# Triangular inverses of a chunked recurrence by 32x32 blocks, with the value products moved beside the state's

**Profile.** The page is one execution under the profiler, slowest core; times in us unless marked ns, Lnnn a source line. Parts: engine busy times, 40 slices in busy tenths (PEclk is TensorE's granted clock), DMA queues, the critical chain, the costliest instruction groups (busy, mean ns, idle before and its releaser), DMA issues. The chain is left out here.

```text
span 2446.0 us, 50603 instructions
## 1 busy us (share of the span) xinstructions
PE 2352.2 (96%) x21666; PEld 2240.6 (92%) x21666; DVE 1107.6 (45%) x2446; ACT 386.4 (16%) x890; POOL 537.6 (22%) x278
## 2 busy tenths in 40 slices
PE   6999999999999989999888898999999999999997
PEld 5899999999999989888568885999999999999997
DVE  3634443334444365434676665147333444433344
ACT  4100000000000142434621123140000000000003
POOL 2412112212121032101331124313211212122111
PEclk8999999999999999999999999999999999999999
DMA  9232231110111042000310002332111011111102
GB/s 340 78 108 73 86 103 52 34 51 26 43 51 52 26 125 70 27 27 27 134 43 4 5 8 71 106 104 69 52 35 51 17 51 51 51 51 34 51 9 74
DMA packets 160634, 151.22 MB, mean 62 GB/s; under 512 B 21488, under 2 KB 141985, under 8 KB 160088
## 3 DMA queue, kind: packets, MB, share of 16 engines
q1 hardware_dynamic: 159960, 146.75, 19.2%
q10 hardware_dynamic: 144, 2.23, 0.2%
q0 software_dynamic: 384, 0.07, 0.0%
HBM read 137.98 MB, written 11.34 MB: 61 GB/s over the span
## 5 line engine op out<-in xcount | busy, mean ns | idle before, releaser
L487 PE MATMUL bank<-hh,f_up_hi 128*128 128x368 f32 (+1 forms) x2064 | 676.8, 328 | 1.9 <-POOL hl L412 1.0
L489 PE MATMUL bank<-hh,f_up_lo 128*128 128x368 f32 (+1 forms) x2064 | 674.7, 327 | 0.0
L488 PE MATMUL bank<-hl,f_up_hi 128*128 128x368 f32 (+1 forms) x2064 | 674.0, 327 | 0.0
L1224 DVE TENSOR_TENSOR f_prod<-f_silu,bank 128x368 f32<-128x368 f32 x132 | 70.3, 532 | 766.4 <-PE bank L489 760.1
L502 DVE SCALAR_TENSOR_TENSOR x<-bank,mods,x 128x368 f32<-128x368 f32 (+1 forms) x544 | 306.3, 573 | 200.4 <-PE bank L489 187.5
L487 PEld LDWEIGHTS bank<-hh,f_up_hi 128*128 128x128 f32 x2064 | 387.3, 188 | 7.4 <-issue 7.3
L488 PEld LDWEIGHTS bank<-hl,f_up_hi 128*128 128x128 f32 x2064 | 387.4, 188 | 0.0
L489 PEld LDWEIGHTS bank<-hh,f_up_lo 128*128 128x128 f32 x2064 | 387.4, 188 | 0.0
L955 POOL TENSOR_TENSOR f_up_lo<-f_up_raw,f_up_hi 128x2048 fp32r<-128x2048 f32 x44 | 203.3, 4621 | 776.8 <-DVE f_up_hi L1211 776.8
L487 PE MATMUL bank<-f_a_hi,f_dn_hi 128*128 128x368 f32 (+1 forms) x1056 | 346.6, 328 | 0.8 <-DVE f_scratch L505 0.8
L489 PE MATMUL bank<-f_a_hi,f_dn_lo 128*128 128x368 f32 (+1 forms) x1056 | 345.3, 327 | 0.0
(11 more groups left out here) (383 smaller groups left out, 2883.2 us busy)
## 6 DMA issues: line engine op xcount, KB each, us to landing
f_up_raw<-in_ffn_w_gu SPq DMA_DIRECT2D x88, 512.0 KB, 5.0
f_dn_raw<-in_ffn_w_down SPq DMA_DIRECT2D x22, 1024.0 KB, 7.5
ada<-in_w_ada SPq DMA_DIRECT2D x12, 1024.0 KB, 16.2
late<-in_w_ada SPq DMA_DIRECT2D x12, 1024.0 KB, 5.0
w_in_raw<-in_w_in SPq DMA_DIRECT2D x16, 512.0 KB
gates<-in_w_ada SPq DMA_DIRECT2D x8, 1024.0 KB, 5.8
x_in<-in_x_prompt SPq DMA_DIRECT2D x8, 512.0 KB, 8.5
gate<-in_w_ada SPq DMA_DIRECT2D x4, 1024.0 KB, 4.9
```

Of the source, the lines that this page charges most:

```text
L487: pe.matmul(out, wh, rh, start=(n == 0), stop=False)
L488: pe.matmul(out, wh, rl, start=False, stop=False)
L489: ins = pe.matmul(out, wl, rh, start=False, stop=(n == last))
L1224: dve.tensor_tensor(prod[u % 2][:, 0:n], silu[u % 2][:, 0:n], k.psum[2 * (u % 2) + 1][:, 0:n], ALU.mult).then_inc(up_free, 1)
```

**Timings so far.**

| | us |
|---|---|
| median of 3 runs (2446.28 to 2450.88) | 2446.55 |
| span of the profiled execution | 2446.0 |
| loop of the recurrence, about | 1244 to 1450 |

**Computes.**

```python
def wkv7_step(S, inp):
    r, d, k, v, a, b = inp
    sa = jnp.einsum('bhij,bhj->bhi', S, a)
    S = S * d[:, :, None, :] + sa[..., None] * b[:, :, None, :] + v[..., None] * k[:, :, None, :]
    return S, jnp.einsum('bhij,bhj->bhi', S, r)
...
    seq = tuple(t.transpose(1, 0, 2, 3) for t in (rh, dh, kh, vh, -kk, kk * ah))
    S_new, o = lax.scan(wkv7_step, S0.astype(f32), seq)
```

**Change tried.** The inverse is kept as its 32x32 diagonal blocks: t, x and the transpose tt hold 32 columns instead of 64, four blocks on the 128 partitions, and the levels 2 to 16 run as products of 32x32 tiles (`blocks_mm`: 16 products where there were 8). Level 32 becomes two half products that make the off-diagonal block of the transpose; ScalarE copies the diagonal blocks (`diagonal`) and that corner (`corner`) into the 64x64 matrix that the sequence reads. The first transpose is made by a TensorE product with the identity (`turned`) and a ScalarE copy, where GpSimd made it before. The products of keys and values run beside the state's products (`seq_w`, `seq_from_state`, `seq_u`) instead of beside the inverse's. The next Gram products on the same banks wait for `whole`, which the corner's copy sets.

```diff
-LEVELS = (1, 2, 4, 8, 16, 32)
+LEVELS = (1, 2, 4, 8, 16)
+QB = 32
...
@@ -2232,10 +2230,11 @@
             keys_vector(dve)
 
 
-LOCAL_LEVELS = LEVELS[1:]
-LEVEL_STEPS = [f"{s}{m}" for m in LOCAL_LEVELS for s in ("x", "t", "tt") if (s, m) != ("t", LOCAL_LEVELS[-1])]
+BLOCK_LEVELS = LEVELS[1:]
+LOCAL_LEVELS = BLOCK_LEVELS + (QB,)
+LEVEL_STEPS = [f"{s}{m}" for m in BLOCK_LEVELS for s in ("x", "t", "tt")] + [f"x{QB}"]
 LOCAL_LAST = LEVEL_STEPS[-1]
-LOCAL_PE = ["gram_b", "gram_k", "gram_a", "tok"] + LEVEL_STEPS
+LOCAL_PE = ["gram_b", "gram_k", "gram_a", "tok", "x2", "turned"] + LEVEL_STEPS[1:] + [f"tt{QB}"]
 LOCAL_DVE = ["mask_b", "mask_k", "level1"] + LEVEL_STEPS
 SEQ_PE = ["w", "u", "o", "s"]
@@ -2265,11 +2264,10 @@
 
     def __init__(self, k, s, at):
         self.s = s
-        self.t = k.at(f"t{s}", at, [P, PAIRS, HD])
-        self.x = k.at(f"x{s}", at + KB, [P, PAIRS, HD])
+        self.t, self.x, self.tt = (k.at(f"{n}{s}", at + 512 * j, [P, PAIRS, QB]) for j, n in enumerate(("t", "x", "tb")))
         self.bank = [k.psum[2 * s + n] for n in range(2)]
-        self.pe, self.dve, self.tok, self.tt_done = (
-            k.sem(f"local{s}_{n}") for n in ("pe_steps", "dve_steps", "tok_done", "tt_done"))
+        self.pe, self.dve, self.tok, self.tt_done, self.whole = (
+            k.sem(f"local{s}_{n}") for n in ("pe_steps", "dve_steps", "tok_done", "tt_done", "whole_done"))
 
     def x_bank(self, m):
@@ -2292,6 +2290,19 @@
     for m in range(PAIRS):
         for r in HALVES:
             ins = pe.matmul(out[r, m], lhs[r, m], rhs[r, m], start=start and m == 0, stop=stop and m == PAIRS - 1)
+    return ins
+
+
+QUADS = [(slice(QB * q, QB * q + QB), slice(QB * (q % 2), QB * (q % 2) + QB)) for q in range(P // QB)]
+UPPER, LOWER = QUADS[0::2], QUADS[1::2]
+
+
+def blocks_mm(pe, out, lhs, rhs):
+
+    for m in range(PAIRS):
+        for r, cols in QUADS:
+            ins = pe.matmul(out[r, m, 0:QB], lhs[r, m, cols] if lhs.shape[-1] == HD else lhs[r, m], rhs[r, m],
+                            start=(m == 0), stop=(m == PAIRS - 1))
     return ins
 
 
...
@@ -2428,25 +2445,9 @@
                 ins = pool.tensor_tensor(dst[:].rearrange("p m (s t) -> p m s t", t=TSEQ), x.rearrange("p m (s t) -> p m s t", t=TSEQ),
                                          ends, ALU.mult)
             ins.then_inc(ends_done, 1)
-            def folded(name):
-                return k.c(f"{name}_folded").unsqueeze(1).broadcast_to([P, PAIRS, HD])
-
-            def first_inverse(st, c):
-
-                cs = sets[c % 4]
-                pool.wait_ge(st.dve, count(LOCAL_DVE, c // 2, "mask_b"))
-                pool.tensor_tensor(cs.tt[:], cs.mb[:, 0], folded("lev1T"), ALU.mult)
-                pool.drain()
-                pool.tensor_tensor(cs.tt[:], cs.tt[:], folded("ident"), ALU.add).then_inc(st.tt_done, 1)
-
-            for c in range(NCHUNK):
-                first_inverse(streams[c % 2], c)
-                m = (c - 3) // 2
-                if c % 2 and 0 <= m < PAIRS:
-
-                    pool.wait_ge(state_done, 2 * m + 1)
-                    pool.tensor_tensor(k.bon[:, m], k.bon[:, m], k.u[:, 8 + m], ALU.mult).then_inc(bonus_full, 1)
-            first_inverse(streams[0], SAMPLE_CHUNK)
+            for m in range(PAIRS):
+                pool.wait_ge(state_done, 2 * m + 1)
+                pool.tensor_tensor(k.bon[:, m], k.bon[:, m], k.u[:, 8 + m], ALU.mult).then_inc(bonus_full, 1)
@@ -2495,12 +2496,13 @@
         @block.tensor
         def _(pe):
             ident = k.c("ident")
+            block_eye = in_blocks("ident_block")
             eye = k.c("ident_folded").unsqueeze(1).broadcast_to([P, PAIRS, HD])
 
             def grams(st, c):
                 n = c // 2
                 if n >= 1:
-                    pe.wait_ge(st.dve, count(LOCAL_DVE, n - 1, LOCAL_LAST))
+                    pe.wait_ge(st.whole, n)
                 b, kk = b_of(c), k_of(c)
                 ar = a_and_r[:, :, 0:PAIRS, HD * c:HD * c + HD].rearrange("p g m j -> p m g j")
@@ -2539,54 +2541,70 @@
                 if c:
                     pe.wait_ge(seq_act, count(SEQ_ACT, c - 1, "o"))
 
-            def x_step(st, c, m, cross=None):
+            def x_step(st, c, m):
                 n = c // 2
                 pe.wait_ge(st.dve, count(LOCAL_DVE, n, "level1" if m == 2 else f"t{m // 2}"))
-                out, lhs, rhs = half(st.x_bank(m), 0), sets[c % 4].mb[:, 0], st.t[:]
-                if cross is None:
-                    ins = heads_mm(pe, out, lhs, rhs)
-                else:
-                    ins = heads_both(pe, (out, lhs, rhs, True, True), cross)
-                ins.then_inc(st.pe, 1)
+                blocks_mm(pe, half(st.x_bank(m), 0), sets[c % 4].mb[:, 0], st.t[:]).then_inc(st.pe, 1)
+
+            def turned(st, c):
+
+                n = c // 2
+                pe.wait_ge(st.tok, n + 1)
+                blocks_mm(pe, half(st.bank[1], 0), st.t[:], block_eye).then_inc(st.pe, 1)
 
             def t_step(st, c, m):
                 n = c // 2
                 pe.wait_ge(st.dve, count(LOCAL_DVE, n, f"x{m}"))
                 if m == 2:
-                    pe.wait_ge(st.tok, n + 1)
                     pe.wait_ge(st.tt_done, n + 1)
-                heads_mm(pe, half(st.t_bank(m), 1), sets[c % 4].tt[:], st.x[:]).then_inc(st.pe, 1)
-
-            def tt_step(st, c, m, cross=None):
-                if m == LOCAL_LEVELS[-1]:
-                    pe.wait_ge(st.dve, count(LOCAL_DVE, c // 2, f"x{m}"))
-                out, lhs, rhs = half(st.x_bank(m), 0), st.x[:], sets[c % 4].tt[:]
-                if cross is None:
-                    ins = heads_mm(pe, out, lhs, rhs)
-                else:
-                    ins = heads_both(pe, (out, lhs, rhs, True, True), cross)
+                blocks_mm(pe, half(st.t_bank(m), 1), st.tt[:], st.x[:]).then_inc(st.pe, 1)
+
+            def tt_step(st, c, m):
+                blocks_mm(pe, half(st.x_bank(m), 0), st.x[:], st.tt[:]).then_inc(st.pe, 1)
+
+            def x_last(st, c):
+
+                pe.wait_ge(st.dve, count(LOCAL_DVE, c // 2, f"t{BLOCK_LEVELS[-1]}"))
+                out, lhs = half(st.x_bank(QB), 0), sets[c % 4].mb[:, 0]
+                for m in range(PAIRS):
+                    for (upper, _), (lower, cols) in zip(UPPER, LOWER):
+                        ins = pe.matmul(out[lower, m, 0:QB], lhs[upper, m, cols], st.t[upper, m], start=(m == 0), stop=(m == PAIRS - 1))
                 ins.then_inc(st.pe, 1)
 
-            def seq_w(c, cross=None):
-
-                cs, st = sets[c % 4], streams[c % 2]
+            def tt_last(st, c):
+
+                pe.wait_ge(st.dve, count(LOCAL_DVE, c // 2, LOCAL_LAST))
+                out = half(st.x_bank(QB), 0)
+                for m in range(PAIRS):
+                    for (upper, _), (lower, _) in zip(UPPER, LOWER):
+                        ins = pe.matmul(out[upper, m, 0:QB], st.x[lower, m], st.tt[lower, m], start=(m == 0), stop=(m == PAIRS - 1))
+                ins.then_inc(st.pe, 1)
+
+            def seq_w(c):
+
+                st = streams[c % 2]
                 if c == 0:
                     pe.wait_ge(state_zero, 2)
                 else:
                     pe.wait_ge(state_done, c)
                 pe.wait_ge(st.dve, count(LOCAL_DVE, c // 2, LOCAL_LAST))
                 pe.wait_ge(w_begun, c + 1)
-                if cross is None:
-                    ins = heads_mm(pe, w_ps, a_of(c), state[:], False, True)
-                else:
-                    ins = heads_both(pe, (w_ps, a_of(c), state[:], False, True), cross)
-                ins.then_inc(seq_pe, 1)
+                o_free(c)
+                heads_both(pe, (w_ps, a_of(c), state[:], False, True), value_o(c)).then_inc(seq_pe, 1)
+
+            def seq_from_state(c):
+
                 pe.wait_ge(o_begun, c + 1)
-                heads_mm(pe, o_ps, state[:], r_of(c), False, False)
+                heads_both(pe, (o_ps, state[:], r_of(c), False, False), value_s(c))
 
             def seq_u(c):
                 pe.wait_ge(seq_act, count(SEQ_ACT, c, "w"))
-                heads_mm(pe, u_ps, sets[c % 4].tt[:], w_new[:]).then_inc(seq_pe, 1)
+                pe.wait_ge(streams[c % 2].whole, c // 2 + 1)
+                straight = (u_ps, sets[c % 4].tt[:], w_new[:], True, True)
+                if c + 1 < NCHUNK:
+                    heads_both(pe, straight, value_w(c + 1)).then_inc(seq_pe, 1)
+                else:
+                    heads_mm(pe, *straight).then_inc(seq_pe, 1)
 
             def seq_so(c):
                 cs = sets[c % 4]
...
@@ -2715,74 +2734,70 @@
 
             for i in range(NI):
                 c0, c1 = 2 * i, 2 * i + 1
+                p, q = c0 - 2, c1 - 2
                 s0, s1 = streams
                 grams(s0, c0)
                 grams(s1, c1)
                 if i:
-                    seq_w(c0 - 2, value_s(c0 - 2))
+                    seq_w(p)
                 turns(s0, c0)
                 if i:
-                    seq_u(c0 - 2)
```

(127 more changed lines are left out.)

**After the run.** Change in run time: +4.4%.

| | before | after |
|---|---|---|
| median, us | 2446.41 | 2551.52 (2549.12 to 2558.88, 4 runs) |
| ratio, 95% interval | | 1.0438 [1.0417, 1.0459] |
| span of the profiled execution, us | 2446.0 | 2547.3 |

The page of the kernel after: busy time and instructions of each engine, the 40 slices (now 64 us each; PEclk is TensorE's granted clock), and the row of the queue that brings instructions (packets, MB, share of the DMA engines).

A forecast was written before the change was run, and what follows sets the result against it. TensorE's inverse products were taken to bound the recurrence's 26 us turn. Savings of 0.5 to 4 us a turn, about 1 us given back, made 3 to 21 us over seven turns; 17 us, less 1 to 2, gave 2431 us (2408 to 2456).

The forecast's parts named there:

- the price of the instructions: In the recurrence's loop, half again as many TensorE instructions give back about 1 us a turn in issue gaps.
- The low end of its sum: A turn of the recurrence's loop gets 0.5 us shorter if a block product takes 0.5 us.
- The single steps: In a turn: block product 0.27 or 0.5 us, VectorE step of 128 elements 0.29 us, short ScalarE copy about 0.27 us.
- the lower of two estimates for a block product of 32 records: In the inverse: smaller weights halve the time per record, 0.27 us a block product, about 4 us less a turn.
- The rival in the prediction: Inverse's 32x32 tiles keep 30 ns a record: block product 0.95 us, about 10 us a turn added, near 2520 us; slower 0.17.

**Why the prediction was wrong.**

**The main cause.** The change raised TensorE's records in a turn of the recurrence's loop from 896 to 1,344 in a program that is written out, and TensorE gets instructions for only 128 records in about 3.7 us. Seven packets of instructions at that pace are 26 us, and a turn took 25.6 us before; ten and a half are 39 us, and a turn took 38.2 us after. TensorE's idle time that the profile puts down to nothing it shows ("issue") went from 2.0 to 10.7 us a turn, most of it in gaps that lie 128 records apart. Over the whole kernel the instruction queue brought 148 packets instead of 119, and 29 x 3.72 us = 108 us, where 105 us were lost. The step was shown by itself: 2,048 records of 32x32 tiles, waiting for nothing, cost 60.5 us when written out and 22.3 us as a loop whose instructions were loaded once.

**The step that failed** is the price of the instructions. The prediction followed the products of both streams through a turn, found 4 us to gain, and set down about 1 us a turn for "half again as many TensorE instructions". It cost more than the whole gain: a turn grew by 12.6 us. The low end of its sum, half a microsecond gained a turn, even left that 1 us out; with it that end is a loss. The trace before held the clue twice. Idle time put down to "issue" stood in it, 12.4 us in six turns, at gaps 128 records apart; and in the middle levels, where TensorE had no gaps, a 64x64 product of 16 records took 0.47 us, which is 128 records in 3.7 us, about the pace at which the packets came (3.80 us each over the loop). TensorE was busy 90% of the time and was at the same time supplied at its limit, or close to it, so the time that the array took was not what a turn could be shortened by.

The Trainium skill (Runtime: NRT & Kernel Launch, section Instruction fetch mechanics) says that an engine's instructions are refilled in blocks of 256, and that the cost of crossing into the next block is mostly hidden. The trace agrees with the first: 128 records, a weight load and a product each, from gap to gap. It differs on the second for TensorE with short products: 1.5 to 2.4 us of waiting at each block in the run of 2,048 records written out, at 13 ns a record in between. The measurement decides.

**The single steps were priced rightly at full clock.** 0.27 us was the lower of two estimates for a block product of 32 records, and 0.26 us was measured between gaps at a granted clock of 1.00 (0.43 us at 0.50, where most of them ran); VectorE's 128-element step took 291 ns against 290, ScalarE's block copies 295 and 256 ns against 270. It was worth nothing, since none of these engines was the limit: even at the low clock 128 records took 1.93 us, and the next 128 started 3.73 us after the first of them.

**The rival in the prediction had the side and not the reason.** It said that 32x32 tiles might keep 30 ns a record, and put 2520 us on it. Products on these tiles take 8 ns a record between gaps at full clock, 13 to 14 ns at half, and 10.9 ns as a loop loaded once; the 28 to 30 ns in the mean are those of the instruction supply.

**The low clock is a consequence.** The mean granted clock in the loop fell from 1.00 to 0.64, between its levels of 2.4 and 1.2 GHz. The 2,048 records on 32x32 tiles ran at 0.93 as a loop without gaps and at 0.56 written out with gaps, so the tiles aren't what brings it down. With twelve long products a turn added to the changed kernel it rose to 0.86; the time was 2565.38 us, 14 us more, of which the long products' own time can be a part, and the packets came no faster (77 in 290 us, 78 without them). With the block products in bfloat16, which halves their records, the clock stayed at 0.67 and the time went down to 2461.84 us, 11 us over the kernel before.

**The other half of the change costs nothing.** Moving the products of keys and values beside the state's, with the 64x64 inverses left alone, took 2445.18 us, a ratio of 0.9979 [0.9964, 0.9995].

**Open.** Of the 11 us that the bfloat16 run lies over the kernel before, it isn't known what is the low clock, the change's added steps (the turned products and ScalarE's copies) or the second mask operation of VectorE that this run needed. Whether the kernel before would gain from fewer records wasn't tried. Adding tiny one-column products to the kernel before gave 2566.58 us, but they took some 10 us a turn of TensorE's own time, so that run tells nothing on the cause. What sets the pace of about 3.7 us a packet isn't shown.

**What to carry to other kernels.**

In code that is written out, count TensorE's records as well as its array time: a float32 product leaves two, and here 128 of them took at least 3.5 us or so to be supplied, about 28 ns each, with 64x64 tiles before and with 32x32 tiles after. Splitting products into smaller tiles can pay only while the mean stays above that; below it, a one-pass type and a loop that is loaded once helped here (fewer and larger products should, which wasn't tried). Before trusting a sum of busy times, divide the length of a stretch by its records, and look whether idle time put down to "issue" comes at even counts of records.

**What the runs showed of the hardware.**

- The supply has a pace of its own: 3.80 us a packet in the loop before, 3.72 us after, 3.73 us for records that wait for nothing (single packets 3.45 to 4.00 us), while the queue's packets keep the DMA engines busy only 1.8% of the stretch.
- A loop on TensorE is not loaded again: 1,664 records of its 256 instructions ran in 18.13 us with no gap, and the instruction queue brought 2 packets between 1240 and 1262 us, while the loop ran from 1241.6 to 1265.4 us. The Trainium skill (Advanced Engine Details and Errata, section ISA Cache) gives a line of the instruction store as 256 instructions. That is the size that the gaps of the same products written out show: 128 records, each a weight load and a product.
- The granted clock went with the gaps, not with the size of the tiles: 0.93 for 32x32 products as a loop without gaps and 0.56 for the same products written out, which wait after every 128 records.
